# Splitting 576 moving columns as 512 + 64 where they were 288 + 288, with accumulators as one contiguous range

**Profile.** One profiled execution on the slowest core, in us unless ns is written; L12 is line 12 of the kernel. 1 busy time (PEld: TensorE's weight loads), 2 busy tenths in 40 slices (PEclk: granted clock), 3 DMA queues, 4 the chain that ended last, 5 costly groups with the idle time before them and its releaser, 6 DMA issues.

```text
span 2575.8 us, 42363 instructions
## 1 busy us (share of the span) xinstructions
PE 2418.6 (94%) x16423; PEld 2226.9 (86%) x16427; DVE 1088.9 (42%) x1349; ACT 379.5 (15%) x842; POOL 1046.9 (41%) x622
## 2 busy tenths in 40 slices
PE   8999999899467899999999999999988999999997
PEld 7999999439345668999999999999986689999996
DVE  4443413134997354644431444431324446444212
ACT  2000001220123331200000100000103312000001
POOL 4554555203001002555555555555540025555552
PEclk9999999759567899999999999999995579999998
DMA  5343533504001243333323333322440012333231
GB/s 129 79 104 87 143 95 83 109 0 105 0 1 35 76 139 77 78 82 81 81 79 85 82 82 82 83 80 81 121 114 1 0 33 75 82 81 82 79 85 52
DMA packets 377976, 196.05 MB, mean 76 GB/s; under 512 B 66435, under 2 KB 374508, under 8 KB 377868
## 3 DMA queue, kind: packets, MB, share of 16 engines
q1 hardware_dynamic: 365404, 178.69, 28.0%
q10 hardware_dynamic: 12128, 15.68, 2.1%
q0 software_dynamic: 352, 0.43, 0.1%
HBM read 191.58 MB, written 11.64 MB: 79 GB/s over the span
## 4 chain that ended last, share of the span: by engine, by line
PE 77%; DVE 10%; SPq 5%; issue 3%; ACT 2%; DMA 2%; POOL 2%; ACTq 0%; DVEq 0%; POOLq 0%
PE psum L507 63%; SPq L371 2%; PE psum L643 2%; PE psum L618 2%; PE psum L683 1%; SPq L364 1%; PE psum L823 1%; PE psum L813 1%; PE psum L633 1%; DVE scpA L1549 1%; DVE mx8pA L1547 1%; DMA WST<-in_ffn_w_gate 1%; POOL WSP L466 1%; DVE scwA L1492 1%; DVE listsA L1491 1%
## 5 line engine op out<-in xcount | busy, mean ns | idle before, releaser
L507 PE MATMUL psum<-XH,WSP 128*128 128x288 f32 (+1 forms) x6688 | 1171.6, 297 | 7.7 <-DVE XL L1195 3.2
L507 PEld LDWEIGHTS psum<-XH,WSP 128*128 128x128 f32 (+1 forms) x6688 | 989.3, 189 | 11.8 <-DVE XL L1195 4.1
L464 POOL CAST WSP<-WST 128x1024 fp32r<-128x1024 f32 (+1 forms) x305 | 313.0, 1026 | 1307.0 <-PE psum L507 1187.6
L466 POOL TENSOR_TENSOR WSP<-WST,WSP 128x1024 fp32r<-128x1024 f32 (+1 forms) x305 | 732.4, 2401 | 24.4
L507 PE MATMUL psum<-XL,WSP 128*128 128x288 f32 x3344 | 717.6, 296 | 0.0
L507 PEld LDWEIGHTS psum<-XL,WSP 128*128 128x128 f32 x3344 | 540.4, 189 | 0.0
L507 PE MATMUL psum<-GH,WSP 128*128 128x288 f32 x2688 | 467.7, 296 | 1.4 <-POOL WSP L466 1.4
L507 PEld LDWEIGHTS psum<-GH,WSP 128*128 128x128 f32 x2688 | 396.2, 189 | 1.6 <-POOL WSP L466 1.6
L507 PE MATMUL psum<-GL,WSP 128*128 128x288 f32 x1344 | 287.9, 296 | 0.0
L1253 DVE TENSOR_TENSOR us<-psum,rstd 128x576 f32<-128x576 f32 x84 | 63.7, 758 | 457.8 <-PE psum L507 457.8
L1223 DVE SCALAR_TENSOR_TENSOR X<-psum,X 128x576 f32<-128x576 f32 x48 | 36.4, 757 | 439.5 <-PE psum L507 439.5
(11 more groups left out here) (238 smaller groups left out, 1667.9 us busy)
## 6 DMA issues: line engine op xcount, KB each, us to landing
WST<-in_ffn_w_gate SPq DMA_DIRECT2D x168, 256.0 KB, 3.9
WST<-in_ffn_w_up SPq DMA_DIRECT2D x168, 256.0 KB, 3.9
WST<-in_ffn_w_down SPq DMA_DIRECT2D x192, 224.0 KB, 3.4
WST<-in_a_w_in SPq DMA_DIRECT2D x28, 256.0 KB, 4.6
kv0A<-in_cache_kv SPq DMA_DIRECT2D x48, 128.0 KB, 2.3
kv2A<-in_cache_kv SPq DMA_DIRECT2D x48, 128.0 KB, 2.3
WST<-in_b_w_in SPq DMA_DIRECT2D x20, 256.0 KB, 4.2
kscr<-in_cache_idx SPq DMA_DIRECT2D x128, 32.0 KB, 2.0
```

Source lines behind the costliest of these rows:

```text
L464: nc.gpsimd.tensor_copy(WSP[s][:, 0, 0:width], WST[s][:, 0:width]).then_inc(w_hi, 1)
L466: nc.gpsimd.tensor_tensor(WSP[s][:, 1, 0:width], WST[s][:, 0:width], WSP[s][:, 0, 0:width].bitcast(F32), ALU.subtract).then_inc(w_split, 1)
L507: ins = mm(out[0:width, h, :], w[:, part, b * width:(b + 1) * width], x[:, h * HALF:(h + 1) * HALF], start=first and k == 0, stop=last and ...
```

**Old kernel.**

- median of three runs: 2578.91 us
- lowest, highest: 2574.45, 2579.98 us
- the profiled execution: 2577.67 us, its span 2575.8 us
- mean granted TensorE clock over the span: 0.914 of 2.4 GHz
- TensorE matmul busy: 2418.6 us (94%)
- TensorE weight load busy: 2226.9 us (86%)
- Vector engine busy: 1088.9 us (42%)
- GpSimd busy: 1046.9 us (41%)
- Scalar engine busy: 379.5 us (15%)
- share of L507 (`mm3`) in the chain that ended last: 63%

**Reference program.**

```python
def rmsnorm(x, g):
    xf = x.astype(jnp.float32)
    y = xf * lax.rsqrt(jnp.mean(xf * xf, axis=-1, keepdims=True) + RMS_EPS)
    return (y * g.astype(jnp.float32)).astype(x.dtype)

def swiglu(h, w_gate, w_up, w_down):
    return (jax.nn.silu(h @ w_gate) * (h @ w_up)) @ w_down

def reference(x_prompt, x_sample, ...):
    for i in range(DEPTH):
        xp = xp + 0.5 * swiglu(rmsnorm(xp, ffn_norm[i, 0]), ffn_w_gate[i, 0], ffn_w_up[i, 0], ffn_w_down[i, 0])
        xs = xs + 0.5 * swiglu(rmsnorm(xs, ffn_norm[i, 0]), ffn_w_gate[i, 0], ffn_w_up[i, 0], ffn_w_down[i, 0])
        hp = rmsnorm(xp, mix_norm[i])
        hs = rmsnorm(xs, mix_norm[i])
        # layer 0: mixer A, selected sparse attention; layer 1: mixer B, window attention. Both end in o @ w_out
...
        xp = xp + yp
        xs = xs + ys
        # and a second swiglu half step for each group
...
```

**Patch.** Each weight tile works on columns 0 to 511 (the prompt) and then on columns 512 to 575 (the samples) where it worked on 0 to 287 and 288 to 575. The number of matmuls and of weight loads is the same, and so is the number of columns in all. An accumulator is columns 0 to 575 of two neighbouring banks as one range, where it was a strided view of 2 x 288; the instructions of the Vector engine that read accumulators lose that view. The statistics (sums of squares over a tile of ones) are split in the same way.

```diff
-HALF = TOK // 2
+GROUPS = (slice(0, SEQ), slice(SEQ, TOK))
...
-        STAT = PS[3]
-
-        def halves(ap):
-            return ap.rearrange("p (h t) -> p h t", h=2)
+        PSF = [psum[:, 2 * k:2 * k + 2, :].rearrange("p k c -> p (k c)")[:, 0:TOK] for k in range(4)]
+        STAT = PSF[3]
...
         def acc(k):
-            return PS[k % RING][:, :, 0:HALF]
+            return PSF[k % RING]
...
                 for k, (part, x) in enumerate(((0, H), (0, L), (1, H))):
-                    for h in range(2):
-                        ins = mm(out[0:width, h, :], w[:, part, b * width:(b + 1) * width],
-                                 x[:, h * HALF:(h + 1) * HALF], start=first and k == 0, stop=last and k == 2)
+                    for c in GROUPS:
+                        ins = mm(out[0:width, c], w[:, part, b * width:(b + 1) * width], x[:, c],
+                                 start=first and k == 0, stop=last and k == 2)
                 return ins
...
-                for h in range(2):
-                    ins = mm(STAT[:, h, 0:HALF], ones[:, :], ssum[:, h * HALF:(h + 1) * HALF], start=True, stop=True)
+                for c in GROUPS:
+                    ins = mm(STAT[:, c], ones[:, :], ssum[:, c], start=True, stop=True)
...
-                    stt(halves(X[:, d, :]), acc(aend + d % 2), scale, halves(X[:, d, :]), ALU.mult, ALU.add)\
+                    stt(X[:, d, :], acc(aend + d % 2), scale, X[:, d, :], ALU.mult, ALU.add)\
...
-                        tt(halves(g), acc(a), halves(rstd[:, :]), ALU.mult).then_inc(acc_evac, 1)
+                        tt(g, acc(a), rstd[:, :], ALU.mult).then_inc(acc_evac, 1)
...
```

More of the change, by code:

```diff
@@ L513, in square_sums @@
                 pe.wait_ge(sq_done, d + 1)
-                for h in range(2):
-                    ins = mm(STAT[:, h, 0:HALF], ones[:, :], sq[:, h * HALF:(h + 1) * HALF], start=d == 0,
-                             stop=d == ND - 1)
+                for c in GROUPS:
+                    ins = mm(STAT[:, c], ones[:, :], sq[:, c], start=d == 0, stop=d == ND - 1)
                 return ins
@@ L1234, in rms @@
                     dve.sem_inc(sq_used, 1)
-                ts(halves(rstd[:, :]), STAT[:, :, 0:HALF], 1.0 / D, EPS, ALU.mult, ALU.add).then_inc(var_done, 1)
+                ts(rstd[:, :], STAT, 1.0 / D, EPS, ALU.mult, ALU.add).then_inc(var_done, 1)
                 dve.wait_ge(sd_done, e + 1)
@@ L1249, in ffn @@
                         dve.wait_ge(w_used, used(n) + k)
-                        tt(halves(g), acc(a), halves(rstd[:, :]), ALU.mult).then_inc(acc_evac, 1)
+                        tt(g, acc(a), rstd[:, :], ALU.mult).then_inc(acc_evac, 1)
                         dve.wait_ge(w_used, used(n + 1) + k)
                         dve.wait_ge(gh_ready, gh_base(name) + j + RING * i)
-                        tt(halves(us[:, :]), acc(a + 1), halves(rstd[:, :]), ALU.mult).then_inc(acc_evac, 1)
+                        tt(us[:, :], acc(a + 1), rstd[:, :], ALU.mult).then_inc(acc_evac, 1)
                         dve.wait_ge(acc_evac, RING + a + 2 + k)
@@ L1268, in project @@
                 for k, (rows, dst, factor) in enumerate(outs):
-                    src, r = acc(a)[rows], halves(rstd[rows, :])
+                    src, r = acc(a)[rows], rstd[rows, :]
                     if factor == 1.0:
-                        ins = tt(halves(dst), src, r, ALU.mult)
+                        ins = tt(dst, src, r, ALU.mult)
                     else:
-                        ins = stt(halves(dst), src, factor, r, ALU.mult, ALU.mult)
+                        ins = stt(dst, src, factor, r, ALU.mult, ALU.mult)
                 ins.then_inc(acc_evac, 1)
```

**After the run.** Change in run time: +20.4%.

The changed kernel takes 3107.91 us (median of four runs, 3106.61 to 3108.28) where the kernel before takes 2579.44 us in the same runs: a ratio of 1.2045, with a 95% interval of 1.2015 to 1.2075. It is 528 us slower. The span of the profiled execution is 3104.8 us, and the mean granted clock is 0.928, no lower than before.

A forecast was written before the change was run, and what follows sets the result against it. The prediction took TensorE's matmul pace to bound the kernel: 2579 us plus 528 us for 7,032 pairs made 3107 us, put at 3095 us for waits that take back a little, range 2950 to 3150 us.

The forecast's parts named there:

- TensorE sets the end where the change acts, and what the Vector engine gains doesn't count: Feed-forward stretch at full clock: TensorE busy all 80 us, Vector engine about half, so gains on accumulator reads count nothing.
- A load costs 0.85 ns per weight column, 109 ns for a tile: Weight loads of TensorE: about 0.85 ns per column of weights, some 109 ns of work for a full tile.
- Only one load runs ahead: Matmul pairs: one load can run ahead, hidden behind 512 columns (227 ns) but not behind 64 (27 ns).
- Two loads ahead: Strongest opposing case: 220 ns of load hide in 240 ns of columns, pair 267 ns, about 2577 us; same given 0.04.
- The short matmul costs a load, 115 ns, whatever its columns: Matmul of 64 columns in each pair: its load is not hidden, so it costs a load, 115 ns.
- A pair goes from 267 to 342 ns, and 7,032 pairs make 528 us, 3107 us in all: Costliest line, 14,064 matmuls: 75 ns more per pair, +528 us if all at full clock and nothing else had waited.
- The stretches in which TensorE waits for weights or activations take back a little, so 3095: Stretches where TensorE waits for weights or activations: they take back a little, so 3095 us was put for 3107.

**Why the prediction was right.**

The main cause: every matmul brings its own weight load, only one load runs ahead, and a load of 128 float32r weight columns takes about 110 ns. (The three products of `mm3` each need two matmuls with the same weight tile, a pair.) Behind 288 columns (120 ns) it is covered. Behind 64 columns (27 ns) it is not, and TensorE, which bounds the kernel wherever these matmuls stand, waits for it once in each of 7,032 pairs. A pair goes from 267 to 342 ns, and 7,032 x 75.5 ns = 531 us against 528 measured. At 128 and at 8 columns in the short matmul its cost stays the same, and with half as many weight columns it falls, so it is the load and not the columns.

Point by point:

- *TensorE sets the end where the change acts, and what the Vector engine gains doesn't count.* Right. With the contiguous accumulators and 288 + 288 columns the kernel took 2576.8 us, 1.0007 times the kernel before (0.9997 to 1.0017). The Vector engine's reads of the accumulators were not faster at all, 758 and 757 ns with either layout.
- *A load costs 0.85 ns per weight column, 109 ns for a tile.* Right in kind, a little high in size. With 64 weight columns in place of 128 behind a short matmul, a pair became 51 ns shorter, 0.80 ns for each column left out; the changed kernel's timeline has the second of two full loads 0.11 us after the first. The Trainium skill, page "TensorE: Matmul & The Clock Gate", section "LDWEIGHTS (loading the stationary operand)", gives P / 1.2 ns for P weight columns, an estimate of 107 ns for 128. This case's trace agrees with it: 0.11 us between the starts, and 0.80 ns per column against 0.83.
- *Only one load runs ahead.* The prediction assumed it and had no row for it; the traces bear it out. In the changed kernel the load for the next long matmul starts at 1201.54 us, the moment at which the short one starts, and not during the long one, which had begun by 1201.22. Two loads ahead would have left the pair at 267 ns. The same page of the Trainium skill says, in "The mechanism", that the engine pulls a load ahead of matmuls in flight when it goes to the background weight buffer. The trace agrees as far as it shows: the load for the short matmul starts 0.11 us after that for the long one, at 1201.30 us, with the long matmul in flight. Which buffer it goes to isn't shown.
- *The short matmul costs a load, 115 ns, whatever its columns.* Right, and it needed the runs, since the prediction took 115 ns from matmuls of 64 columns in full float32, which could have been a cost of the columns. With 448 + 128 columns a pair took 313 ns and the kernel 2901 us; 128 columns at four times their cost would have made 427 ns and 3706 us. With 8 columns in two of three short matmuls a half step of 3,024 matmuls took 517.38 us at full clock, against 517.41 with 64. (That kernel's total, 3252 us, is longer for another reason, told in the last section.)
- *A pair goes from 267 to 342 ns, and 7,032 pairs make 528 us, 3107 us in all.* Right: 403.18 us became 517.41 for a half step of 3,024 matmuls, and the time 3107.9.
- *The stretches in which TensorE waits for weights or activations take back a little, so 3095.* This small step missed in size. Only 2 to 3 us were taken back (531 us of pairs against 528 to 529 measured), among them a wait for weights of 1.4 us in the kernel before: TensorE, not GpSimd or the transfers, had set the pace in nearly all of `mm3`. The reduction of 12 us had no row behind it, and the plain sum, 3107 us, was nearer than the number that was put in its place. That it came within 1 us is in part luck, as its 75 ns for a pair, 75.5 measured, and the 2 to 3 us that came back make up for each other.

**What to carry to other kernels.**

When a product needs two matmuls for each weight tile, cut the moving columns so that each part covers the weight load of the next one: here 288 + 288 cover it, 448 + 128 cost 326 us and 512 + 64 cost 528 us, at the same total of columns. At full clock the cost of a pair here is the sum, over its two matmuls, of the larger of load (about 115 ns) and columns (with some 13 ns beside); add that up, and not the columns alone. Whether the second load of the same weight tile can be left out was not tried. Columns and loads must be told apart by changing one of them at a time, and the pace read from stretches of equal clock.

**What the hardware showed that was not expected.**

TensorE's clock can stay at half while the engine is never without a matmul. In the kernel whose second and third products had short matmuls of 8 columns (3252.26 us), the granted clock was 0.50 in two runs of 432 matmuls in sequence, 137.5 and 138.4 us long (but for the first microsecond of the first), with matmul records covering nearly all of the time. Before the first of them the clock had been at 1.00, at the end of the attention, where TensorE had idle time (7.41 us busy of 10); it fell about 1 us after the stream of `mm3` matmuls had begun, at 1149.95 us. The stretches of that kernel (start and end us, length, then busy us and records of TensorE, its weight loads, the Vector engine, the Scalar engine and GpSimd, TensorE's clock, and what the DMA engines did):

```profile
1140.00:1150.00 10.00, 7.41 (x56) 6.11 (x55) 5.72 (x17) 2.44 (x10) 0.00 (x0) 1.00 0.00 0
1150.00:1160.00 10.00, 10.00 (x35) 8.52 (x35) 0.00 (x0) 0.00 (x0) 0.00 (x0) 0.55 0.01 2
```

The changed kernel, with 64 columns in every short matmul, had the same drop at the same place of the program, but its clock came back within the same stream:

```profile
1120.00:1130.00 10.00, 7.88 (x59) 6.46 (x57) 5.44 (x17) 2.96 (x10) 0.00 (x0) 1.00 0.00 0
1130.00:1135.00 5.00, 4.52 (x17) 3.85 (x18) 0.41 (x2) 0.00 (x0) 0.00 (x0) 0.66 0.00 0
1135.00:1140.00 5.00, 5.00 (x31) 4.36 (x30) 0.00 (x0) 0.00 (x0) 0.00 (x0) 1.00 0.02 3
```

With 8 columns the clock came back only after the stream had been broken: after both runs of 432 by the two full float32 matmuls of the statistics, which leave four records (the clock was at 1.00 from 1291 us on, where these had ended at 1289.69), and after a run of 144 matmuls, which was slow as well, by transposes. Behind the first run of 432, a piece of 3,024 `mm3` matmuls then ran at 2.4 GHz but for its first microsecond, with the same mixture of 512 and 8 columns. So the same stream ran for hundreds of microseconds at full clock, and for over 130 us at half. The Trainium skill, page "TensorE: Matmul & The Clock Gate", section "What's actually happening", says that "the default state is throttled, and activity releases the throttle". By the records this stream didn't release it, though TensorE was 100% busy in both states; with 64 columns it did. What the chip counts was not tried, and whether the statistics and the transposes or something beside them ended the slow stretches stays open; it was seen in one execution of one kernel. Its cost was clear: 142 of the 144 us by which fewer columns made that kernel slower.
